# Eight-core block pair: early key weights, fp32 score-weighted rows, and values ahead of a gate

## The chip, the cores and the metric

The program runs on the 8 NeuronCores of one Trainium2 chip, the same code on each with its own 64 of 512 tokens in the second half. The time is that of the device, in microseconds (us), of the slowest core.

## The reference, cut to what matters

Two blocks follow each other on 512 tokens of width 1024: `first_block` (mLSTM, pooling and memory attention, then `w_out`), and `second_block`, in which the change lies.

```python
p = jnp.einsum('btd,de->bte', h, w_in[l]) + b_in[l]
a_u, a_v, q, k, v, r, a_low, g_a, g_b = jnp.split(p, SPLIT_POINTS, axis=-1)
y_a = spatial_gating(a_u, a_v, sg_ln_g[l], sg_ln_b[l], sg_w_s[l], sg_b_s[l])
log_f = jax.nn.log_sigmoid((a_low @ gla_w_gate2[l] + gla_b_gate[l])) / GLA_GATE_TEMP
o = gla_chunked(q, k, v, log_f)                       # 4 heads, keys 128, values 256
o = o * lax.rsqrt(jnp.mean(jnp.square(o), axis=-1, keepdims=True) + LN_EPS)
y_b = (o.reshape(bsz, t, GLA_VAL_DIM) * gla_norm_g[l]) * jax.nn.silu(r)
m = jax.nn.sigmoid(g_a) * y_a + jax.nn.sigmoid(g_b) * y_b
h = layer_norm(DEEPNORM_ALPHA * h + m @ w_out[l], ln1_g[l], ln1_b[l])
f = jnp.square(jax.nn.relu(h @ w_ff1[l])) @ w_ff2[l]
h = layer_norm(DEEPNORM_ALPHA * h + f, ln2_g[l], ln2_b[l])
```

## The kernel before

**The first block** is computed by all cores alike. Its products are split: an operand is written as a high and a low part in fp32r, and `three` (L629 to L631) multiplies high by high, high by low and low by high. ScalarE makes the high part by a copy, VectorE the low one by a subtraction. The last of it is `w_out_products` (L935): output products of four 512-wide pieces, with `turn_row` (L724) between them, which turns the finished rows of x1 into `x1T` banks; ScalarE copies a bank into `act_t_hi` (L1530), VectorE makes `act_t_lo` and frees the bank.

**The second block** works on a core's own 64 tokens. Scores need the keys of all tokens: `keys(h, m)` (L923) is the product for head h and half m of the tokens, by split key weights `k2_w_hi`/`k2_w_lo` (L1538 and `key_weights_lo`). Then come gate logits, the cumulative log decay (`cum_log_f`), decayed keys and queries, and scores: `past_products` for tokens before the own 64, `level_products` for the own ones in 6 levels, whose decays lie in `level_decay`. Instead of values, the scores weigh x1 itself (`weighted_x1`, L1161: 32 sets of three split matmuls, `x1_hi`/`x1_lo` by `scores_t_hi`/`scores_t_lo`), and the result meets the value weights in `gla_values` (L1189), with a term for the bias from the sums of the scores. The gates and inputs `a_u`, `a_v`, `g_a`, `r`, `g_b` and the products `w_out2`, `ff1_0..3`, `ff2_0..3` are `rows_product` (L1052) of fp32 on two halves of 64 rows side by side.

**Weights** of the second block stream as 34 blocks of 2 MB (the last four 1 MB), in the order of `own_list`, on SyncE's queue by `load_own` (L2522), into 11 places of 16 KB a partition (`RING`, by the table `place_of`). A place is filled again when TensorE has used its block; places whose memory holds other tiles first join the ring later. SyncE issues in order, so a wait holds all blocks behind it. Place 5 (`A + 40K`) and place 7 (upper half of `TURNED`, where the low part of turned x1 and later `x1_hi` lie) are two of those.

**What sets the order** is the program of each engine, written out by hand. TensorE's is the list at L1225; the ones of ScalarE and VectorE take the banks in the same order. `full` waits for a bank that TensorE has filled, `drained` for one that was emptied, `take` for a free one. `keep_warm` (L1209) issues matmuls on ones while TensorE would wait. ScalarE's part around the change, at the end of the first block:

```python
act.wait_ge(vo_lo, wo_count(M4))
key_weights_hi(0)
key_weights_hi(1)
act.wait_ge(bias_in, 16 * 2)
act.activation(BIAS_HI[LO:, :], BIAS_RAW[LO:, :], ACT.Copy).then_inc(bias_hi, 1)
...
x1_turned(0)
x1_turned(1)
```

`wo_product(4, ...)` into banks 6 and 7 (key `("wo", 6, 1)` is bank 7) is the product between whose halves `turn_row` of row 0 stands, and `turn_row` of row 1 follows it.

## Time and profile before

| | us |
|---|---|
| median of 3 runs | 543.56 (542.32 to 544.45) |
| the profiled execution | 541.26 |
| its span, slowest cores (6, 4) | 539.3, 539.1 |
| spans of cores 0 and 3 | 536.5, 537.7 |
| spans of cores 1, 2, 5, 7 | 530.0, 528.0, 529.2, 529.3 |
| busy TensorE, VectorE, ScalarE, GpSimd (core 4) | 515.6, 311.4, 227.8, 36.0 |

The span runs from the first to the last instruction of a core; the execution's own time has some 2 us around it. The page shows core 4; the rows of timelines and windows are those of core 6, the slowest, with times from its first instruction. A row of the timeline merges equal instructions; an fp32 matmul leaves two records there, a split one (fp32r) one.

### The profile page before, as it was taken

The numbers are of one execution on the slowest core, as the hardware profiler recorded it, in microseconds if no ns is written. First come the engines' busy times: TensorE is split into PE (matmuls) and PEld (weight loads), VectorE is DVE, ScalarE is ACT, GpSimd is POOL, SyncE is SP. The second block draws the span as 40 slices with busy tenths as digits, with TensorE's granted clock in tenths as the row PEclk, the third lists the DMA queues.
The fourth block names the chain that finished last, engine by engine and source line by source line (L and its number), as shares of the span: only waits on it lengthen the run. The fifth ranks groups of instructions, "written<-read, shape, count | busy, mean of one in ns | idle before, by whom it ended". The sixth has DMA issues, their size and how long they took to land.

```text
span 539.1 us, 6830 instructions; the slowest of 8 cores (528.0 to 539.3 us)
## 1 busy us (share of the span) xinstructions
PE 515.6 (96%) x2769; PEld 382.3 (71%) x2769; DVE 311.4 (58%) x443; ACT 227.8 (42%) x301; POOL 36.0 (7%) x62
## 2 busy tenths in 40 slices
PE   6799999999999999999999999999999999999964
PEld 5786888888888888888888887863766945533321
DVE  2469767787877876677899768555248222300002
ACT  3577557547744316735355346455343210011000
POOL 0033101000000010000000102100001002000000
PEclk9999999999999999999999999999999999999998
DMA  7795677570422221320286667999949999999992
GB/s 187 223 336 223 164 285 188 95 218 3 154 80 79 78 79 33 111 94 23 103 273 193 115 225 239 329 349 324 338 136 311 306 318 337 306 362 337 343 382 84
DMA packets 14271, 112.69 MB, mean 209 GB/s; under 512 B 2076, under 2 KB 2908, under 8 KB 5536
## 3 DMA queue, kind: packets, MB, share of 16 engines
q1 hardware_dynamic: 12080, 101.21, 54.4%
q0 software_dynamic: 1792, 10.76, 10.0%
q8 instruction: 22, 0.36, 0.3%
q10 hardware_dynamic: 368, 0.28, 0.2%
q14 instruction: 9, 0.07, 0.1%
HBM read 111.98 MB, written 0.27 MB: 208 GB/s over the span
## 4 chain that ended last, share of the span: by engine, by line
PE 82%; DMA 11%; DVE 3%; SPq 1%; issue 1%; ACT 1%; POOL 0%; POOLq 0%; DVEq 0%
PE bank L629 19%; PE bank L631 19%; PE bank L630 19%; PE bank L1052 12%; DMA own_w<-in_w_own 6%; DMA w_raw_vm<-in_w_blocks 3%; PE bank L1131 3%; PE bank L724 2%; DMA w_raw<-in_w_blocks 2%; PE bank L840 2%; PE bank L1200 1%; SPq L2527 1%; DVE w_lo L1732 1%; PE bank L1087 1%; PE bank L1214 1%
## 5 line engine op out<-in xcount | busy, mean ns | idle before, releaser
L629 PE MATMUL bank<-act_t_hi,w_hi 128*128 128x512 f32 x224 | 88.0, 393 | 0.0
L631 PE MATMUL bank<-act_t_hi,w_lo 128*128 128x512 f32 x224 | 87.3, 390 | 0.0
L630 PE MATMUL bank<-act_t_lo,w_hi 128*128 128x512 f32 x224 | 87.2, 389 | 0.0
L1732 DVE TENSOR_TENSOR w_lo<-w_raw,w_hi 128x2048 fp32r<-128x2048 f32 (+2 forms) x25 | 46.4, 1864 | 34.5 <-ACT w_hi L1290 23.5
L631 PEld LDWEIGHTS bank<-act_t_hi,w_lo 128*128 128x128 f32 x224 | 42.0, 188 | 8.9
L630 PEld LDWEIGHTS bank<-act_t_lo,w_hi 128*128 128x128 f32 x224 | 42.1, 188 | 8.5
L629 PEld LDWEIGHTS bank<-act_t_hi,w_hi 128*128 128x128 f32 x224 | 42.1, 188 | 8.5
L2403 DVE BATCH_NORM_STATS2 bn<-bank 128x6 f32<-128x512 f32 x2 | 1.4, 700 | 70.0 <-PE bank L1052 70.0
L1290 ACT ACTIVATE w_hi<-w_raw 128x2048 fp32r<-128x2048 f32 (+1 forms) x19 | 33.7, 1773 | 8.4 <-PE bank L631 7.0
L1052 PE MATMUL bank<-own_w,hidden_t 128*64 128x512 f32 x128 | 28.7, 596 | 4.9 <-DMA own_w<-in_w_own 4.9
L1052 PE MATMUL bank<-own_w,h_t 128*64 128x512 f32 x128 | 28.1, 594 | 0.5 <-DVE h_t L2419 0.5
L1052 PE MATMUL bank<-own_w,x_t_chunk 128*64 128x512 f32 x128 | 28.3, 595 | 0.0
L629 PE MATMUL bank<-w_hi,y_left_hi 128*128 128x512 f32 x72 | 28.2, 392 | 0.0
L631 PE MATMUL bank<-w_hi,y_left_lo 128*128 128x512 f32 x72 | 28.1, 390 | 0.0
L630 PE MATMUL bank<-w_lo,y_left_hi 128*128 128x512 f32 x72 | 28.0, 389 | 0.0
L1052 PEld LDWEIGHTS bank<-own_w,hidden_t 128*64 128x64 f32 x128 | 8.9, 137 | 23.3 <-issue 17.3
L1884 DVE SCALAR_TENSOR_TENSOR qk<-bank,vector_columns_sb,qk 128x511 f32<-128x511 f32 (+2 forms) x24 | 17.9, 748 | 8.2 <-ACT qk L1480 7.6
L1052 PEld LDWEIGHTS bank<-own_w,h_t 128*64 128x64 f32 x128 | 9.8, 137 | 16.8 <-issue 16.2
L1052 PEld LDWEIGHTS bank<-own_w,x_t_chunk 128*64 128x64 f32 x128 | 8.8, 137 | 17.0 <-issue 17.0
L1712 ACT ACTIVATE relu_rows<-bank 128x512 f32<-128x512 f32 x4 | 2.4, 598 | 42.6 <-PE bank L1052 42.6
L1501 ACT ACTIVATE y_left_hi<-y 128x1024 fp32r<-128x1024 f32 x9 | 9.4, 1053 | 22.1 <-PE bank L631 16.7
L629 PE MATMUL bank<-act_t_hi,k_w_hi 128*128 128x256 f32 x64 | 18.6, 290 | 0.0
(395 smaller groups left out, 1106.4 us busy)
## 6 DMA issues: line engine op xcount, KB each, us to landing
own_w<-in_w_own SPq DMA_DIRECT2D x30, 2048.0 KB, 19.6
w_raw<-in_w_blocks SPq DMA_DIRECT2D x19, 1024.0 KB, 5.8
w_vo_sums<-in_vo_quadrants POOLq DMA_DIRECT2D x4, 1024.0 KB, 7.9
w_out_sums<-in_wo_quadrants POOLq DMA_DIRECT2D x4, 1024.0 KB, 9.2
own_w<-in_w_own SPq DMA_DIRECT2D x4, 1024.0 KB, 35.4
...
```

What stands on the lines that cost most here:

```text
L629: pe.matmul(dst, lh, rh, start=start, stop=False, skip_group_check=onto)
L630: pe.matmul(dst, lh, rl, start=False, stop=False, skip_group_check=onto)
L631: return pe.matmul(dst, ll, rh, start=False, stop=stop, skip_group_check=onto)
L724: last = pe.transpose(dst[:, tile_of(i)], src(i), IDENT[:, :])
L840: last = pe.matmul(dst[:, c:c + P + 1], PP[h % 2][:, w:w + P], V[:, i, h, :], start=i == 0, stop=i == j)
L1052: last = pe.matmul(dst[half(e), :], x, w[:, kk, 512 * e:512 * e + 512], start=fresh and k == 0, stop=bool(end) and k == KC - 1)
L1087: last = pe.matmul(dst[0:6 * THIN, :], LOW_W[:, k, :], x[:, k, :], start=k == 0 and x is TH, stop=k == KC - 1 and x is TL)
L1131: last = pe.matmul(dst[i][:, :], X1O[:, k, :], w[:, kk, 512 * i:512 * i + 512], start=False, stop=k == KC - 1)
L1290: act.activation(WH[slot_of(n)][:, c0:w], raw_of(n)[:, c0:w], ACT.Copy).then_inc(w_hi, 1)
L1501: act.activation(wo_left(x)[0][:, :, :], wo_left_of(x), ACT.Copy).then_inc(x_hi, 1)
L1732: return dve.tensor_tensor(dst, src, hi.bitcast(f32), ALU.subtract)
L1884: ins = dve.scalar_tensor_tensor(QK[:, c, back:S], b[:, 0:S - back], col(C_CW + 8 * (3 - back) + c), QK[:, c, back:S], ALU.mult, ALU.add)
```

## The change

1. The key weights of heads 0 and 1 move to `A + 40K` and `A + 48K`, those of heads 2 and 3 to `A + 56K` and `A + 64K`. ScalarE waits for bank 7 of the output product before the first of them, and no longer ahead of head 2. The second product of head 1's keys goes ahead of the turned queries and the gate logits.
2. Place 5 joins the ring behind head 1's keys instead of the last key, and place 7 behind the last key instead of weighted x1, each four blocks earlier in the list.
3. The level decays lie in PSUM banks 0, 1 and 7, exponentiated in three pieces and multiplied in six.
4. `weighted_x1` multiplies the fp32 rows of x1 by the fp32 scores, one matmul instead of three. The splits of rows and scores go. The sums are four matmuls into four groups of 32 partitions, and the bias of the values is a tile with four rows set, the rest zero.
5. Values and mixer go ahead of `g_b`, and their weights too. The gate is applied to `o` in halves, the residual goes ahead of `w_out2`, and the ten warm-up matmuls of that place go.
6. Layer norm 1 and both turns (`o`, `ln1_rows`) work in halves; in `row_stats` a copy comes after the two small operations.

```diff
-    for name, c0 in (("a_u", 0), ("a_v", D), ("g_a", low0 + THIN), ("r", 4 * D), ("g_b", low0 + THIN + D), ("v2", 3 * D)):
+    for name, c0 in (("a_u", 0), ("a_v", D), ("g_a", low0 + THIN), ("r", 4 * D), ("v2", 3 * D), ("g_b", low0 + THIN + D)):
...
     KEY_W = [[at(f"k2_w{h}_{s}", [P, KC, P], A + (o + 4 * i) * K1, f32r) for i, s in enumerate(("hi", "lo"))]
-             for h, o in enumerate((56, 64, 40, 48))]
-    X1H = at("x1_hi", [P, TT, D], TURNED + 16 * K1, f32r)
-    X1L = at("x1_lo", [P, TT, D], A, f32r)
-    SCORES_H = at("scores_t_hi", [P, TT, H * OWN], A + 56 * K1, f32r)
-    SCORES_L = at("scores_t_lo", [P, TT, H * OWN], A + 71 * K1, f32r)
+             for h, o in enumerate((40, 48, 56, 64))]
...
-    LEVEL_E = at("level_decay", [P, LEVELS, H, OWN], A + 56 * K1)
...
-    PSUMS = at("score_sums", [1, H * OWN], A + 70 * K1)
+    PSUMS = at("score_sums", [P, H * OWN], A + 70 * K1)
...
-    V_BIAS = at("v_bias_row", [1, 2, GW], A + 66 * K1)
+    V_BIAS = at("v_bias_rows", [P, 2, GW], A + 66 * K1)
...
-        place_of = [9, 8, 0, 1, 3, 2, 4, 9, 0, 1, 3, 2]
+        place_of = [9, 8, 0, 1, 3, 2, 4, 9]
+        EARLY_KEYS = len(place_of)
+        place_of += [5, 0, 1, 3, 2]
         LATE = len(place_of)
-        place_of += [5, 6, 4, 9, 0, 1]
+        place_of += [6, 7, 4, 9, 5, 0]
         LAST_PLACE = len(place_of)
-        place_of += [(7, 10, 3, 2, 5, 6, 4, 9, 0, 1)[(i - LAST_PLACE) % 10] for i in range(LAST_PLACE, len(streams))]
+        place_of += [(10, 1, 3, 2, 6, 7, 4, 9, 5, 0)[(i - LAST_PLACE) % 10] for i in range(LAST_PLACE, len(streams))]
...
+        def level_decay(i):
+
+            return bank[(0, 1, 7)[i]][:, :].rearrange("p (l h t) -> p l h t", l=2, h=H)
...
             def weighted_x1():

-                pe.wait_ge(scores_lo, 1)
-                pe.wait_ge(x1_rows_lo, TT)
+                pe.wait_ge(own_scores, 1)
+                for i in range(2): drained(pe, ("past", i))
                 for c in range(KC):
                     key = ("bt", c // 2)
                     dst = take(c // 2, key) if c % 2 == 0 else bank[c // 2]
                     r = slice(256 * (c % 2), 256 * (c % 2) + 256)
                     for j in range(TT):
-                        last = three(dst[:, r], X1H[:, j, tile_of(c)], X1L[:, j, tile_of(c)], SCORES_H[:, j, :], SCORES_L[:, j, :],
-                                     j == 0, j == TT - 1)
+                        last = pe.matmul(dst[:, r], RES[:, j, tile_of(c)], PT[:, j, :], start=j == 0, stop=j == TT - 1)
                     if c % 2: give(last, key)
                 dst = take(7, "sums")
                 for j in range(TT):
-                    pe.matmul(dst[0:1, 0:H * OWN], ONE[:, :], SCORES_H[:, j, :], start=j == 0, stop=False)
-                    last = pe.matmul(dst[0:1, 0:H * OWN], ONE[:, :], SCORES_L[:, j, :], start=False, stop=j == TT - 1)
+                    last = pe.matmul(dst[32 * j:32 * j + 32, 0:H * OWN], ONES[:, 0:32], PT[:, j, :], start=True, stop=True)
                 give(last, "sums")
...
-                        pe.wait_ge(v_bias_in, 16)
+                        pe.wait_ge(v_bias_in, 16 * TT)
                         for h in order:
-                            pe.matmul(dst[h % 2][half(h // 2), 0:DV], PSUMS[0:1, OWN * h:OWN * h + OWN], V_BIAS[0:1, h // 2, DV * (h % 2):DV * (h % 2) + DV],
+                            pe.matmul(dst[h % 2][half(h // 2), 0:DV], PSUMS[:, OWN * h:OWN * h + OWN], V_BIAS[:, h // 2, DV * (h % 2):DV * (h % 2) + DV],
                                       start=False, stop=False)
...
             queries()
             a_low()
             keys(0, 1)
+            keys(1, 1)
             drained(pe, "q2")
             turn_own(Q_ROWS, 2, 7, "q_t")
             gate_logits()
             rows_product("a_u", 2, own_x, B_AU)
             mixer_values()
-            keys(1, 1)
             for h in (2, 3):
                 for m in range(2): keys(h, m)
             rows_product("g_a", 6, own_x, B_GA)
@@ -1242,18 +1253,22 @@
             weighted_x1()
             pe.wait_ge(u_gated, 1)
             turn_own(AU, 4, 6, "u_t")
+            gla_values()
+            mixer()
             rows_product("g_b", 3, own_x, B_GB)
-            mixer()
-            gla_values()
-            keep_warm(WARM_O, 2)
-            for i in range(2): drained(pe, ("o", i))
-            turn_own(ON, 4, 6, "o_t")
-            rows_product("w_out2", 7, lambda k: when("o_t", m_ready, MT_, k), between=lambda dst: residual(dst, lambda k: X1O[:, k, half(1)]))
+            w_out2 = take(7, "w_out2")
+            residual(w_out2, lambda k: X1O[:, k, half(1)], begin=True)
+            for i in range(2):
+                pe.wait_ge(on_ready, i + 1)
+                turn_half(ON, i, (6, 5)[i], "o_t")
+            rows_product("w_out2", 7, lambda k: when("o_t", m_ready, MT_, k), onto=w_out2, end="w_out2")
             keep_warm(WARM_STATS, 2)
             row_stats(0)
             keep_warm(WARM_NORM, 2)
+            pe.wait_ge(ln1_rows, 1)
+            turn_half(XN1, 0, 1, "h1_t")
             drained(pe, "w_out2")
-            turn_own(XN1, 4, 1, "h1_t")
+            turn_half(XN1, 1, 5, "h1_t")
             for g in range(FF):
                 rows_product(f"ff1_{g}", 2 + g % 2, lambda k: when("h1_t", h1_ready, H1T, k))
...
                 if h == 0:
                     act.wait_ge(own_loaded[place_of[0]], 16)
-                if h == 2:
-                    full(act, ("wo", 0, 1))
+                    full(act, ("wo", 6, 1))
                 act.activation(KEY_W[h][0][:, :, :], ring(0)[:, :, tile_of(h)], ACT.Copy).then_inc(key_w_hi, 1)
...
             keys(0)
+            keys(1)
...
-            keys(1)
             keys(2)
             keys(3)
             act.wait_ge(level_arg, 2 * LEVELS)
-            act.activation(LEVEL_E[:, :, :, :], LEVEL_E[:, :, :, :], ACT.Exp, scale=1 / TEMP).then_inc(level_exp, 1)
-
-            act.wait_ge(x1_done, TT)
-            for j in range(TT):
-                act.activation(X1H[:, j, :], RES[:, j, :], ACT.Copy).then_inc(x1_rows_hi, 1)
+            for i in range(LEVELS // 2):
+                act.activation(level_decay(i), level_decay(i), ACT.Exp, scale=1 / TEMP).then_inc(level_exp, 1)
...
-            act.wait_ge(own_scores, 1)
-            for i in range(2): drained(act, ("past", i))
-            act.activation(SCORES_H[:, :, :], PT[:, :, :], ACT.Copy).then_inc(scores_hi, 1)
-
...
-            b = full(act, "g_b")
-            ins = act.activation(GB[:, :], b[:, :], ACT.Sigmoid)
-            free(ins, "g_b")
             for i in range(2):
                 b = full(act, ("o", i))
                 act.activation(ON[:, 256 * i:256 * i + 256], b[:, 0:DV], ACT.Square, scale=1 / 16,
                                accum_out=OSQ[:, i:i + 1]).then_inc(o_squared, 1)
+            b = full(act, "g_b")
+            act.activation(GB[:, 0:DV], b[:, 0:DV], ACT.Sigmoid).then_inc(gb_sigmoid, 1)
+            free(act.activation(GB[:, DV:], b[:, DV:], ACT.Sigmoid), "g_b")
...
-            dve.wait_ge(level_exp, 1)
-
-            for n, (to, src) in enumerate(((LEVEL_K, K2[:, :, LAST]), (LEVEL_Q, QO[:, :, :]))):
-                if n: dve.wait_ge(level_qk, n)
-                dve.tensor_tensor(to[:, :, :, :], LEVEL_E[:, :, :, :], src.unsqueeze(1).to_broadcast([P, LEVELS, H, OWN]),
-                                  ALU.mult).then_inc(level_qk, 1)
+            for to, src in ((LEVEL_K, K2[:, :, LAST]), (LEVEL_Q, QO[:, :, :])):
+                for i in range(LEVELS // 2):
+                    dve.wait_ge(level_exp, i + 1)
+                    dve.tensor_tensor(to[:, 2 * i:2 * i + 2, :, :], level_decay(i), src.unsqueeze(1).to_broadcast([P, 2, H, OWN]),
+                                      ALU.mult).then_inc(level_qk, 1)
...
-            for i in range(2): drained(dve, ("past", i))
-            dve.wait_ge(scores_hi, 1)
-            lower(SCORES_L[:, :, :], PT[:, :, :], SCORES_H[:, :, :]).then_inc(scores_lo, 1)
-            x1_rows_lower(TT - 1)
...
-            drained(dve, "r")
-            drained(dve, "g_b")
-            link(dve.tensor_tensor(R[:, :], R[:, :], GB[:, :], ALU.mult))
...
+            drained(dve, "r")
             dve.wait_ge(rstd_done, R_O)
             for i in range(2):
                 b, c = full(dve, ("o", i)), slice(256 * i, 256 * i + 256)
                 ins = dve.scalar_tensor_tensor(ON[:, c], b[:, 0:DV], OSQ[:, 2 + i:3 + i], R[:, c], ALU.mult, ALU.mult)
                 free(ins, ("o", i))
-            b = full(dve, "o_t")
+            for i in range(2): drained(dve, ("o", i))
+            for i in range(2):
+                c = slice(256 * i, 256 * i + 256)
+                if i == 0:
+                    dve.wait_ge(gb_sigmoid, 1)
+                else:
+                    drained(dve, "g_b")
+                dve.tensor_tensor(ON[:, c], ON[:, c], GB[:, c], ALU.mult).then_inc(on_ready, 1)
...
-                free(dve.tensor_copy(STAT[:, 0:2], s[:, 0:2]), ("stats", n))
+                link(dve.tensor_tensor(STAT[:, 2:3], MV[:, 0:1], s[:, 0:1], ALU.subtract))
+                dve.scalar_tensor_tensor(STAT[:, 1:2], STAT[:, 2:3], STAT[:, 2:3], s[:, 1:2], ALU.mult, ALU.add).then_inc(row_var, 1)
+                free(dve.tensor_copy(STAT[:, 0:1], s[:, 0:1]), ("stats", n))
                 drained(dve, ("stats", n))
-                link(dve.tensor_tensor(STAT[:, 2:3], MV[:, 0:1], STAT[:, 0:1], ALU.subtract))
...
-            ins = dve.tensor_scalar(XN1[:, :], b[:, :], STAT[:, 0:1], RST[:, 0:1], ALU.subtract, ALU.mult)
+            for i in range(2):
+                c = slice(256 * i, 256 * i + 256)
+                ins = dve.tensor_scalar(XN1[:, c], b[:, c], STAT[:, 0:1], RST[:, 0:1], ALU.subtract, ALU.mult)
+                if i == 0: ins.then_inc(ln1_rows, 1)
             free(ins, "w_out2")
-            b = full(dve, "h1_t")
             for k in range(KC):
-                dve.tensor_scalar(H1T[:, k, :], turned_rows(b)[:, k // 4, k % 4, :], col(C_L1G + k), col(C_L1B + k),
+                b = full(dve, ("h1_t", k // 2 % 2))
+                dve.tensor_scalar(H1T[:, k, :], half_turned(b, k), col(C_L1G + k), col(C_L1B + k),
...
-            pool.dma_start(V_BIAS[:, :, :], a["bias_rows"][2 * B_V:2 * B_V + 2, :].unsqueeze(0)).then_inc(v_bias_in, 16)
+            pool.memset(V_BIAS[:, :, :], 0.0).then_inc(v_bias_zero, 1)
+            pool.wait_ge(v_bias_zero, 1)
+            for j in range(TT):
+                pool.dma_start(V_BIAS[32 * j:32 * j + 1, :, :], a["bias_rows"][2 * B_V:2 * B_V + 2, :].unsqueeze(0)).then_inc(v_bias_in, 16)
...
-            for i in range(7, LATE): load_own(i)
+            for i in range(7, EARLY_KEYS): load_own(i)
+            full(sp, ("k2", 1))
+            for i in range(EARLY_KEYS, LATE): load_own(i)
```

ScalarE at the end of the first block, before (`k_w_hi` are the high parts of the key weights, `own_w` the raw ones, `bank` a PSUM bank; the waits of an instruction stand behind it):

```order
L1575 ACTIVATE a_low_w_hi_lo_thrice<-thin_w_raw 128x24x16 [waits w_vo_lo,thin_in]
L1538 ACTIVATE k_w_hi<-own_w_172 128x1024 [waits own_w_loaded9,w_vo_lo]
L1538 ACTIVATE k_w_hi<-own_w_172 128x1024
L1580 ACTIVATE bias_rows_hi<-bias_rows_raw 16x512 [waits bias_rows_in]
L1581 ACTIVATE bias_rows_hi_lo<-bias_rows_raw 32x512
L1584 ACTIVATE gate_w_hi<-gate_w_raw 32x512 [waits gate2_w_in]
L1584 ACTIVATE gate_w_hi_hi_lo<-gate_w_raw 64x512
L1530 ACTIVATE act_t_hi<-bank 128x4x128 [waits bank_full2]
```

and with the change:

```order
L1589 ACTIVATE a_low_w_hi_lo_thrice<-thin_w_raw 128x24x16 [waits w_vo_lo,thin_in]
L1552 ACTIVATE k_w_hi<-own_w_172 128x1024 [waits bank_full7,own_w_loaded9,w_vo_lo]
L1552 ACTIVATE k_w_hi<-own_w_172 128x1024
L1594 ACTIVATE bias_rows_hi<-bias_rows_raw 16x512 [waits bias_rows_in]
L1595 ACTIVATE bias_rows_hi_lo<-bias_rows_raw 32x512
L1598 ACTIVATE gate_w_hi<-gate_w_raw 32x512 [waits gate2_w_in]
L1598 ACTIVATE gate_w_hi_hi_lo<-gate_w_raw 64x512
L1545 ACTIVATE act_t_hi<-bank 128x4x128 [waits bank_full2]
```

The rows are in the same order; the first `k_w_hi` has got a wait for bank 7.

TensorE from the values (`score_weighted_x_t`, here still behind `g_b`) to the first product with `m_t`, before:

```order
L1200 MATMUL bank<-own_w_168,score_weighted_x_t 64x256 [waits bank_free7,bank_free0,bank_free3,bank_free1,bank_free2,own_w_loaded5]
L1200 MATMUL bank<-own_w_168,score_weighted_x_t 64x256 x15
L1207 MATMUL bank<-v_bias_row,score_sums 64x256 [waits v_bias_row_in]
L1207 MATMUL bank<-v_bias_row,score_sums 64x256 x3
L1200 MATMUL bank<-own_w_169,score_weighted_x_t 64x256 [waits own_w_loaded6]
L1200 MATMUL bank<-own_w_169,score_weighted_x_t 64x256 x15
L1214 MATMUL bank<-ones 128x128 [waits bank_free2]
L1214 MATMUL bank<-ones 128x128 x9
L1117 MATMUL bank<-ident,o_gated_rows 128x128 [waits bank_free6,bank_free1,bank_free0]
L1117 MATMUL bank<-ident,o_gated_rows 128x128 x3
L1052 MATMUL bank<-own_w_167,m_t 64x512 [waits m_t,own_w_loaded4,bank_free7]
```

and with the change, from `g_b` (`half_picks`, `x_t_chunk`), ahead of which values and mixer now stand:

```order
L1043 MATMUL bank<-bias_rows_hi_lo,half_picks 128x512 [waits bank_free3]
L1058 MATMUL bank<-own_w_165,x_t_chunk 64x512 [waits own_w_loaded2]
L1058 MATMUL bank<-own_w_165,x_t_chunk 64x512 x7
L1058 MATMUL bank<-own_w_169,x_t_chunk 64x512 [waits own_w_loaded6]
L1058 MATMUL bank<-own_w_169,x_t_chunk 64x512 x7
L1079 MATMUL bank<-alpha_ident,x_t_chunk 64x128 [waits alpha_ident_set,bank_free7]
L1079 MATMUL bank<-alpha_ident,x_t_chunk 64x128 x7
L1130 MATMUL bank<-ident,o_gated_rows 128x128 [waits bank_free6,o_gated_half]
L1130 MATMUL bank<-ident,o_gated_rows 128x128
L1130 MATMUL bank<-ident,o_gated_rows 128x128 [waits bank_free5,o_gated_half]
L1130 MATMUL bank<-ident,o_gated_rows 128x128
L1058 MATMUL bank<-own_w_170,m_t 64x512 [waits m_t,own_w_loaded7]
```

Between the values and `m_t` now stands `g_b`, the residual (`alpha_ident`) ahead of the turn, the turn is in two, and the warm-up matmuls are gone.

## Rows read from the trace of the kernel before

**Rows 1.** The page's 40 slices of 13.5 us: DMA engines' busy share in tenths

```profile
DMA  7795677570422221320286667999949999999992
```

**Rows 2.** Timeline of TensorE, 504 to 533 us: start us, us, engine, line, [idle <-releaser]

```profile
505.47 7.04 PE L1052 MATMUL bank<-own_w,hidden_t 128*64 128x512 f32 x32
514.67 3.65 PE L1052 MATMUL bank<-own_w,hidden_t 128*64 128x512 f32 x16 [2.17 <-DMA own_w<-in_w_own]
...
530.35 1.94 PE L1052 MATMUL bank<-own_w,hidden_t 128*64 128x512 f32 x8 [0.51 <-DMA own_w<-in_w_own]
```

**Rows 3.** SyncE's weight issues (starts, issue to landing), then windows: last column GB/s

```profile
L2522 SPq DMA_DIRECT2D own_w<-in_w_own x1: 328/328/328, 382.8 to 382.8; - x1
...
DMA to landing us min/median/max: 10.1/10.1/10.1
...
L2522 SPq DMA_DIRECT2D own_w<-in_w_own x2: 328/374/420, 397.2 to 397.6; - x2
...
DMA to landing us min/median/max: 10.8/14.4/18.0
...
392.90:399.00 6.10, 6.10 (x45) 4.85 (x45) 0.90 (x1) 1.81 (x2) 0.00 (x0) 1.00 0.16 27
399.00:530.00 131.00, 124.51 (x767) 63.40 (x762) 30.76 (x49) 19.60 (x31) 5.54 (x11) 1.00 0.98 328
```

**Rows 4.** Timeline of TensorE, 333 to 335 us

```profile
333.41 0.39 PE L631 MATMUL bank<-w_hi,y_left_lo 128*128 128x512 f32 x1
334.31 1.16 PE L724 MATMUL bank<-ident,residual 128*128 128x128 f32 x8 [0.52 <-DVE act_t_lo L1732]
```

**Rows 5.** Timeline of ScalarE, 325 to 331 us

```profile
325.29 2.00 ACT L1538 ACTIVATE k_w_hi<-own_w 128x1024 fp32r<-128x1024 f32 x2
327.82 0.63 ACT L1580 ACTIVATE bias_rows_hi<-bias_rows_raw 16x512 fp32r<-16x512 f32 x1 [0.54 <-DMA bias_rows_raw<-in_bias_rows]
...
330.63 1.09 ACT L1530 ACTIVATE act_t_hi<-bank 128x512 fp32r<-128x512 f32 x2 [0.21 <-PE bank L724]
```

**Rows 6.** Timeline of VectorE, 331 to 334 us

```profile
331.89 0.68 DVE L1732 TENSOR_TENSOR gate_w_hi_hi_lo<-gate_w_raw,gate_w_hi 32x512 fp32r<-32x512 f32 x1
...
333.49 1.27 DVE L1732 TENSOR_TENSOR act_t_lo<-bank,act_t_hi 128x512 fp32r<-128x512 f32 x2
```

**Rows 7.** Windows: us, busy PE, PEld, DVE, ACT, POOL, PEclk, DMA share, GB/s

```profile
7.10:10.20 3.10, 0.00 (x0) 0.00 (x0) 1.29 (x3) 1.27 (x4) 0.00 (x0) 1.00 0.95 243
...
11.60:18.30 6.70, 5.40 (x26) 5.14 (x25) 3.33 (x4) 3.02 (x4) 0.00 (x0) 0.50 0.99 228
```

**Rows 8.** Timeline of TensorE, 14 us, matmuls of 256 columns

```profile
14.16 0.41 PE L629 MATMUL bank<-mem_t_hi,w_hi 128*128 128x256 f32 x1
14.37 0.41 PE L630 MATMUL bank<-mem_t_lo,w_hi 128*128 128x256 f32 x1
```

**Rows 9.** Timeline of TensorE, rows by line, and windows of weighted x1 and its sums

```profile
348.76 3.67 PE L1109 MATMUL bank<-own_w,x_t_chunk 128*64 128x256 f32 x32
...
368.76 14.00 PE L1131 MATMUL bank<-own_w,x_t_chunk 128*128 128x512 f32 x32
...
418.82:430.41 11.59, 11.59 (x97) 11.56 (x98) 1.19 (x2) 2.41 (x4) 0.00 (x0) 1.00 1.00 299
430.41:431.32 0.91, 0.91 (x10) 0.69 (x8) 0.69 (x1) 0.00 (x0) 0.00 (x0) 1.00 0.96 234
```

**Rows 10.** Timeline of TensorE and VectorE, 450 to 459 us

```profile
450.35 2.50 PE L1214 MATMUL bank<-ones 128*128 128x128 f32 x20
...
454.13 3.65 PE L1052 MATMUL bank<-own_w,m_t 128*64 128x512 f32 x16 [0.47 <-DVE m_t L2397]
457.59 1.07 PE L1073 MATMUL bank<-alpha_ident,x_t_chunk 128*64 128x128 f32 x16
...
452.06 0.88 DVE L2392 SCALAR_TENSOR_TENSOR o_gated_rows<-bank,o_mean_square_rstd,r_silu_rows 128x256 f32<-128x256 f32 x2 [6.16 <-POOL o_mean_square_rstd L2444]
```

**Rows 11.** Window from the end of `w_out2` to the first `ff1` matmul

```profile
462.09:467.26 5.17, 4.43 (x38) 4.03 (x37) 2.72 (x8) 0.00 (x0) 0.75 (x2) 1.00 1.02 303
```

More of the change, by code:

```diff
@@ L389, in two_blocks @@
         own_turned, x1_hi = sem("x1_t_chunk"), sem("x1_t_hi")
-        x1_rows_hi, x1_rows_lo, scores_hi, scores_lo = (sem(s) for s in ("x1_rows_hi", "x1_rows_lo", "scores_t_hi", "scores_t_lo"))
-        v_bias_in = sem("v_bias_row_in")
+        v_bias_in, v_bias_zero = sem("v_bias_row_in"), sem("v_bias_zeros_set")
         zeros_set, bias_in, bias_hi, bias_lo = (sem("bias_rows_" + s) for s in ("zeros_set", "in", "hi", "lo"))
@@ L397, in two_blocks @@
         v_var, vhat_done, u_gated, o_squared, m_ready = (sem(s) for s in ("sg_v_var", "v_hat", "u_gated", "o_squared", "m_t"))
+        gb_sigmoid, on_ready = sem("gate_b_half_sigmoid"), sem("o_gated_half")
+        ln1_rows = sem("ln1_rows_first_half")
         half_var, row_var, h1_ready, h2_done = sem("half_row_mean_var"), sem("row_var"), sem("h1_t"), sem("h2_done")
@@ L590, in when_done, with half_turned @@
         def when_done(key, ready, k):
-            return (ready, 1) if k < KC - 1 else (bank_free[turn[key][0]], 1)
+            return (bank_free[turn[key, k // 2 % 2][0]], 1) if k in (5, 7) else (ready, 1)
+        def half_turned(b, k):
+            return b[:, 0:256].rearrange("p (j e t) -> p e j t", e=2, t=OWN)[:, k // 4, k % 2, :]
         def turned_rows(b):
@@ L1060, in when, with residual @@
             def when(key, ready, x, k):
-                if k < KC - 1:
-                    pe.wait_ge(ready, k + 1)
+                if k in (5, 7):
+                    drained(pe, (key, k // 2 % 2))
                 else:
-                    drained(pe, key)
+                    pe.wait_ge(ready, min(k + 1, 6))
                 return x[:, k, :]
-            def residual(dst, x):
+            def residual(dst, x, begin=False):
                 pe.wait_ge(alpha_set, 1)
@@ L1072, in residual @@
                     for e in range(2):
-                        pe.matmul(dst[half(e), tile_of(j)], x(4 * e + j), ALPHA_I[:, :], start=False, stop=False)
+                        pe.matmul(dst[half(e), tile_of(j)], x(4 * e + j), ALPHA_I[:, :], start=begin and j == 0, stop=False)
             def own_x(k):
@@ L1118, in turn_own, with turn_half @@
                 give(last, key)
+            def turn_half(src, i, b, key):
+                dst = take(b, (key, i))
+                for j in range(2):
+                    last = pe.transpose(dst[:, tile_of(j)], src[:, tile_of(2 * i + j)], IDENT[:, :])
+                give(last, (key, i))
             def mixer_values():
@@ L1148, in level_products @@
             def level_products():
-                pe.wait_ge(level_qk, 2)
+                pe.wait_ge(level_qk, LEVELS)
                 for l in range(LEVELS + 1):
@@ L1698, in _ @@
             b = full(act, "sums")
[L1699 removed]
+            ins = act.activation(PSUMS[:, :], b[:, 0:H * OWN], ACT.Copy)
             free(ins, "sums")
[L1701 to L1703 removed]
             for i in range(2):
@@ L2335, in _ @@
             dve.tensor_scalar(VH[:, :], VH[:, :], MV[:, 0:1], RST[:, 0:1], ALU.subtract, ALU.mult).then_inc(vhat_done, 1)
-            def x1_rows_lower(j):
-                dve.wait_ge(x1_rows_hi, j + 1)
-                lower(X1L[:, j, :], RES[:, j, :], X1H[:, j, :]).then_inc(x1_rows_lo, 1)
-            for j in range(TT - 1): x1_rows_lower(j)
             dve.wait_ge(k_decayed, 1)
@@ L2393, in _ @@
                 free(ins, ("o", i))
-            b = full(dve, "o_t")
+            for i in range(2): drained(dve, ("o", i))
[6 more added lines that the diff above has]
+                dve.tensor_tensor(ON[:, c], ON[:, c], GB[:, c], ALU.mult).then_inc(on_ready, 1)
             drained(dve, "u_t")
             for k in range(KC):
-                dve.scalar_tensor_tensor(MT_[:, k, :], turned_rows(b)[:, k // 4, k % 4, :], col(C_GN + k), YA[:, k, :],
+                b = full(dve, ("o_t", k // 2 % 2))
+                dve.scalar_tensor_tensor(MT_[:, k, :], half_turned(b, k), col(C_GN + k), YA[:, k, :],
                                          ALU.mult, ALU.add).then_inc(*when_done("o_t", m_ready, k))
@@ L2500, in _ @@
             rstd(OSQ[:, 2:4], OSQ[:, 0:2], 2, 1.0, LN_EPS)
-            drained(pool, "o_t")
+            drained(pool, ("o_t", 1))
             for to, name in ((L2G, "ln2_g_2"), (L2B, "ln2_b_2")):
```

4 lines of the change are left out of this document (1 added, 3 removed).

## The prediction

> **What bounds the kernel now.** I read the page's slices first. The DMA engines run at nine tenths or more from slice 26 on, with one hole in slice 30 [rows 1]. The change touches the second block, from 325 us on, so I went there stage by stage, on the slowest core.
>
> Its end is bound by weights. The last three quarters of the last product, `ff2`, start at 505.47 us and end at 532.29 (530.35 + 1.94), 26.8 us, though three quarters at 7.04 us each are 21.1 us of work; the 5.7 us between are TensorE waiting for `own_w` blocks [rows 2]. These come in one queue, 2 MB each, and from 399 us to 530 us that queue never rests: 328 GB/s, or 6.4 us a block [rows 3]. The hole in front of it is where it lost time: the block issued at 382.8 us landed at 392.9, the next two were issued at 397.2 and 397.6, when the last key product let go of its place, and landed at 408.0 and 415.6 [rows 3]. In the hole the queue moved 27 GB/s. So there are two chains to the same end: TensorE's own work, which may grow by 5.7 us before it costs anything, and the weight stream, which has to come earlier for anything to be won.
>
> **The change, part by part.** Positive is later, on TensorE.
>
> *Key weights of heads 0 and 1 move to the place of two earlier weight tiles.* They now lie where the last output block of the first part has its split weights. So ScalarE waits for the bank that closes that product before it makes head 0's high part. Now it makes both at 325.29 us, long before [rows 5]. That bank is full when the matmul of 333.41 ends, 333.8 us [rows 4]. Behind this wait on ScalarE stand, in program order, the two high parts (2.0 us), four small splits of bias and gate weights (from 327.82 to 330.42, the 0.21 us of idle before 330.63; 2.6 us) and then the copy `act_t_hi` of the first turned rows [rows 5]. VectorE needs that copy for `act_t_lo`, and the next turn on TensorE, at 334.31, waits for `act_t_lo`; nothing else is in TensorE's order before it. Worked out: ScalarE 333.85 + 2.0 + 2.6 = 338.5, its gate split is ready at 337.9. VectorE then needs 1.6 us from its gate split to `act_t_lo` (331.89 to 333.49 [rows 6]): 339.55. TensorE's turn follows 0.8 us after that now (333.49 to 334.31): 340.4. Instead of 334.3 that is **+6.1 us**, and TensorE is idle for 6.6 us. The cover that hid these splits before was the product at 325 to 333 us; it is on the wrong side of the wait now.
>
> *The clock behind it.* In this trace TensorE stood idle from 7.1 to 10.2 us, and from 11.6 to 18.3 its granted clock was 0.50, 1.2 GHz [rows 7]. At that level a matmul of 256 columns comes every 0.21 us [rows 8], at full rate every 0.12 (96 of them in 11.59 us [rows 9]), so half-rate time costs 0.47 of itself. An idle stretch twice as long should end the same way. If the low level lasts as long as it did there, 6.8 us, and begins inside the idle stretch, it costs between 0.7 us (1.5 us of it over work) and 3.3 (all of it over work). I take **+2.5**, near the upper end, since eight cores draw and the slowest counts.
>
> *Head 1's second key product* goes ahead of the gate logits: same matmuls, zero. Everything between is 3 us later, and its weights landed long before.
>
> *Weighted x1 in fp32 instead of three split products.* Before: 11.6 us, and 0.9 us for the sums [rows 9]. The splits on ScalarE and VectorE go; they were hidden by the product `r` but for 0.3 us. After: 32 fp32 matmuls of 128 by 128 on 256 columns. The 16 of 512 columns at line 1131 took 14.0 us [rows 9], and 32 of half the columns take the same: 14.1. That is **+2.2**. Sums: four fp32 matmuls into four column groups of 32. Two groups of 64 run side by side now (16 matmuls of 256 columns in 3.67 us, line 1109 [rows 9]), where one alone is 0.44. One after another they would take 1.75, all at once 0.45; I take pairs, as in the row, 0.9: **0.0**, with -0.45 and +0.85 as ends. The Trainium skill ("TensorEngine Tiling", Overview) gives up to 4x for a dimension of 32 or less; by it the sums would take 0.45 us and the total would be 0.45 lower. No row here has four groups at once.
>
> *Values ahead of g_b.* Between the last values product and the first with `m_t` there are 3.8 us of warm-up matmuls, turn and waits (450.35 to 454.13), and 0.9 us of alpha products inside the next product [rows 10]: 4.7 us. After, `g_b` covers the squares, the root and the scaling; exposed behind it are half a sigmoid and half a product (two pieces of 256 columns; VectorE's took 0.44 each [rows 10]), a turn of two blocks (0.3), the first piece of `m_t` (0.45) and handovers, with the alpha products beside them: 1.9 us. **-2.75**; ends 0 (all of it exposed) and -3.5. The bias of the values now needs a cleared tile and four transfers instead of one. Their issue starts when the scores are done, some 18 us before their use; at zero. If that cover were gone, the values product would wait for them on TensorE.
>
> *First layer norm in two halves, a copy off its chain.* This stretch is 5.17 us [rows 11]. Half the rows instead of all (0.4), a turn of two ahead of the other, and the small copy moved back; the warm-up matmuls eat some of it: **-0.65**, ends 0 and -1.
>
> *Level decays in PSUM, multiplied in six pieces:* beside `g_a`, off the path; zero.
>
> Sum on TensorE: 6.1 + 2.5 + 2.2 + 0 - 2.75 - 0.65 = **+7.4 us**. The first 5.7 are taken from the waits for weights, which leaves +1.7.
>
> *The ring.* Two places join earlier, so the hole should close. But the blocks that wait for the first part's last product, and all issues that follow TensorE's progress, move with the stall. The issue that waits for the last key product comes at 397.2 + 8.6 = 405.8. Before, it was that of the stream's block 12 (counted from 0), now it is block 13, as one more block has gone ahead of it. At the 10.8 us from issue to landing of that row it lands at 416.6, where block 13 landed at 415.6 before. So the stream comes +1.0 us, not earlier, and its last block 1.0 later, at 531.3; the 1.94 us of work behind it would end at 533.2. TensorE's own chain ends at 532.3 + 1.7 = 534.0. TensorE is last by 0.8 us, and the waits for weights are nearly gone.
>
> The profiled execution took 541.26 us, span 539.3; with +1.7 it gives 543.0. The median of the runs shown is 543.56, 2.3 above that execution; with the same +1.7 it is **545.2 us**, no change within 0.5% (2.7 us), which is about what a measurement of this kernel can tell.
>
> **The rivals.**
> *The wait is free (faster).* If ScalarE passes the new wait without holding TensorE up, 8.6 us of the sum go. TensorE's chain is then at -1.2 and would have 6.9 us more to give, but now only if the stream keeps up: block 13 would be issued at 397.2 onto an empty queue instead of behind block 12, and land near 408 instead of 415.6, 7.6 earlier. Both chains allow about -6.9: 536.6 us. For it speaks the hole, which the new places are there to close; against it the program order, in which I find no way around. Chance 0.13.
> *The clock stays low for twice as long (slower).* Place: from 340.4 us through the last output product and the keys. Twice 6.8 us at half rate costs 6.4 instead of 2.5: +5.6, 549.2 us. It decides from 7.4 us of half-rate work on (3.5 us lost, where the total passes +2.7). For it: two short waits of TensorE stood in the low stretch of 11.6 to 18.3, and the turns behind the stall wait again. Chance 0.17.
> *The values order wins nothing.* If the chain behind `g_b` is as long as the one it replaces, +2.75: 548.0 us. Chance 0.10.
>
> Forecast as above: 0.60. Faster by over 0.5% is the first rival, 0.13; slower the other two, 0.27. The range reaches over both slower cases and takes in the bounds of the unknowns (clock 0.7, sums -0.45, and the stream's floor below it): 541 to 549.
>
> **What would show it.** An idle stretch of TensorE of 6 to 7 us near 334 us, ended by `act_t_lo` (or by ScalarE behind it), with the granted clock at 0.5 behind it; 32 fp32 matmuls in about 14 us at weighted x1; less than 2.5 us between `g_b` and `w_out2`; waits for `own_w` at the end below 2 us in sum. No idle stretch there, or a first key split before 330 us, would show the main step wrong; waits for `own_w` still over 4 us would show that the stream and not TensorE sets the end.

## The result, and the profile after

The changed kernel takes 546.1 us at the median of 22 executions (before, beside them: 544.54), 1.0032 of the kernel before with a 95% interval of 1.0019 to 1.0044: +1.7 us, no change by the bound of 0.5%. Some executions of any kernel, such as that of 610.2 us here, are slow ones, with a lower granted clock on the cores of a die, and the ratios leave them out. The profiled execution took 546.22 us, its slowest core (4) 544.0. It stands 5.0 us above the profiled execution of before and so overstates the difference; the last comparison below has both kernels' traces from one chip.

The stall is there. ScalarE, then VectorE, then TensorE, 331 to 353 us on core 4, where the bank closes 1.2 us later on the core's clock than in the rows of before; start us, us, engine, line:

```profile
335.16 2.00 ACT L1552 ACTIVATE k_w_hi<-own_w 128x1024 fp32r<-128x1024 f32 x2 [8.54 <-PE bank L637]
...
339.68 1.05 ACT L1545 ACTIVATE act_t_hi<-bank 128x512 fp32r<-128x512 f32 x2
```

```profile
336.25 1.23 DVE L1740 TENSOR_TENSOR k_w_lo<-own_w,k_w_hi 128x1024 fp32r<-128x1024 f32 x1 [5.18 <-ACT k_w_hi L1552]
...
341.00 1.27 DVE L1740 TENSOR_TENSOR act_t_lo<-bank,act_t_hi 128x512 fp32r<-128x512 f32 x2
```

```profile
331.24 1.04 PE L730 MATMUL bank<-ident,residual 128*128 128x128 f32 x8
341.82 1.94 PE L730 MATMUL bank<-ident,residual 128*128 128x128 f32 x8 [6.78 <-DVE act_t_lo L1740]
352.90 1.03 PE L730 MATMUL bank<-ident,residual 128*128 128x128 f32 x8
```

ScalarE makes the key splits when the bank is full and not at 325 us [rows 5]; four small splits stand between them and `act_t_hi`; the turn waits for `act_t_lo`, idle 6.78 us. All eight cores show 6.78. The clock behind it, in windows of core 4 (us, busy PE, PEld, DVE, ACT, POOL, PEclk, DMA share, GB/s):

```profile
338.80:345.63 6.83, 3.81 (x13) 3.42 (x14) 6.40 (x13) 3.11 (x6) 0.00 (x0) 0.50 1.00 427
345.63:352.90 7.27, 7.27 (x44) 6.44 (x43) 3.26 (x4) 2.30 (x4) 1.26 (x4) 1.00 0.29 78
```

Granted 0.50, 1.2 GHz: it fell inside the idle stretch, and 3.81 us of the low level lie over work; from the second to the third turn core 4 takes 11.08 us where it took 9.36 before, so half-rate work cost 0.45 of itself. On six cores the low level lasts 6.83 us, on two (0 and 6) 10.24.

Weighted x1, its sums, the values, `g_b`, the turn of `o` and the first layer norm, TensorE's timeline of core 4:

```profile
427.87 14.08 PE L1183 MATMUL bank<-scores_t,residual 128*128 128x256 f32 x64
441.88 0.64 PE L1187 MATMUL bank<-scores_t,ones 128*32 128x256 f32 x8
442.45 0.66 PE L1123 MATMUL bank<-ident,u_gelu_rows 128*128 128x128 f32 x4
...
461.55 1.04 PE L1079 MATMUL bank<-alpha_ident,x_t_chunk 128*64 128x128 f32 x16
462.76 0.77 PE L1130 MATMUL bank<-ident,o_gated_rows 128*128 128x128 f32 x4 [0.17 <-DVE o_gated_rows L2394]
463.74 7.09 PE L1058 MATMUL bank<-own_w,m_t 128*64 128x512 f32 x32 [0.20 <-DVE m_t L2398]
470.75 1.38 PE L1225 MATMUL bank<-ones 128*128 128x128 f32 x10
...
475.37 13.95 PE L1058 MATMUL bank<-own_w,h_t 128*64 128x512 f32 x64
```

From start to start: weighted x1 14.01 us (before 11.59 [rows 9]), sums 0.57 (0.91), residual to `m_t` 2.19 (4.65 with the alpha products, [rows 10]), layer norm 4.62 (5.17 [rows 11]).

The stream: SyncE's issues of blocks 12 and 13 with their landings, the window between the landings of block 13 and the last, and TensorE's waits at the end, core 4:

```profile
L2529 SPq DMA_DIRECT2D own_w<-in_w_own x1: 328/328/328, 394.9 to 394.9; - x1
...
DMA to landing us min/median/max: 11.2/11.2/11.2
...
L2529 SPq DMA_DIRECT2D own_w<-in_w_own x2: 328/381/434, 406.6 to 406.9; - x2
...
DMA to landing us min/median/max: 9.6/13.2/16.8
```

```profile
416.20:535.20 119.00, 116.08 (x670) 58.38 (x669) 19.54 (x41) 14.33 (x26) 7.96 (x15) 1.00 0.96 323
```

```profile
PE bank L1058 <- DMA own_w<-in_w_own: 2.1, 3, 1.3
```

and the same two views of before, core 6:

```profile
415.50:530.30 114.80, 108.01 (x635) 53.78 (x631) 16.03 (x36) 13.57 (x22) 5.49 (x11) 1.00 0.97 329
...
PE bank L1052 <- DMA own_w<-in_w_own: 5.2, 4, 2.2
```

The page's slices show the same, against [rows 1]:

```profile
DMA  7895676570322221320297759698979999999991
```

Slice 30 has gone from four tenths to seven, and slice 26, behind the stall, is down to six.

The hole is smaller: one more block (12) lands in it, at 406.1, block 13 at 416.2 (before 408.0 and 415.5 [rows 3]). Waits for weights are 2.1 us instead of 5.2. But the last 20 blocks need 119.0 us, where those of before took 114.8. The last block lands at 535.2 us, 1.98 us before `ff2` ends; so it is on seven of the eight cores. The stream ends the changed kernel, as it ended the one before.

### The profile page after: what moved, and what is told of

Its sections match the earlier page's. It is cut to its first block, busy times and chain, and to the rows that moved or that the text cites. A ratio compares the mean times of both kernels' runs of the same rounds, so it can differ in the third digit from the quotient of the medians.

```text
span 544.0 us, 6732 instructions; the slowest of 8 cores (532.5 to 544.0 us)
## 1 busy us (share of the span) xinstructions
PE 517.7 (95%) x2717; PEld 383.8 (71%) x2717; DVE 306.1 (56%) x444; ACT 223.5 (41%) x299; POOL 38.5 (7%) x66
## 4 chain that ended last, share of the span: by engine, by line
PE 83%; DMA 10%; DVE 2%; SPq 1%; ACT 1%; issue 0%; POOLq 0%; POOL 0%; DVEq 0%; ACTq 0%
PE bank L635 18%; PE bank L637 18%; PE bank L636 18%; PE bank L1058 12%; DMA own_w<-in_w_own 6%; DMA w_raw_vm<-in_w_blocks 3%; PE bank L1183 3%; PE bank L1144 3%; PE bank L730 2%; DMA w_raw<-in_w_blocks 2%; PE bank L846 2%; PE bank L1211 1%; SPq L2534 1%; DVE w_lo L1740 1%; PE bank L1093 1%; PE bank L1115 1%
```

## The experiments

Cores begin the second block up to 12 us apart, so stages are compared from the first turned row (`turn_row` of row 0, 331.24 above). In both pairs of traces of the kernel before and the changed one, four cores turn it at 329 to 332 us ("late" below) and four at 321 to 325 ("early"). The table is worked out from each core's TensorE timeline as starts less starts, a mean over eight cores; the last stage ends with `ff2`, "waits" are the gaps over 0.25 us in it.

| us | turn 0 to 1 | to turn 2 | to u_t | to ff1 | to the end | waits | sum |
|---|---|---|---|---|---|---|---|
| before | 4.32 | 9.36 | 87.65 | 35.93 | 63.5 | 3.6 | 200.8 |
| e9, before again | 4.31 | 9.35 | 87.65 | 35.93 | 63.6 | 3.4 | 200.8 |
| changed | 10.58 | 11.42 | 89.55 | 32.95 | 60.6 | 1.2 | 205.1 |
| e10, changed again | 10.58 | 11.59 | 89.55 | 32.94 | 60.0 | 0.7 | 204.7 |
| e1, reordered | 3.65 | 9.23 | 89.54 | 32.94 | 61.3 | 1.6 | 196.7 |
| e12, reordered again | 3.65 | 9.23 | 89.55 | 32.92 | 59.9 | 0.6 | 195.2 |
| e2, wait alone | 10.58 | 11.42 | 87.65 | 35.93 | 63.7 | 3.5 | 209.3 |
| e3, old ring | 3.65 | 9.23 | 89.55 | 32.92 | 65.9 | 4.9 | 201.3 |
| e4, 54 matmuls | 15.70 | 9.22 | 89.55 | 32.92 | 60.1 | 0.8 | 207.5 |
| e6, 28 matmuls | 10.58 | 9.35 | 89.55 | 32.92 | 60.6 | 1.1 | 203.0 |
| e11, 28 again | 10.58 | 9.35 | 89.55 | 32.92 | 60.9 | 1.3 | 203.3 |
| e5, extra work | 10.58 | 11.53 | 89.55 | 34.98 | 59.0 | 0.0 | 205.6 |
| e8, reordered, extra | 3.65 | 9.23 | 89.55 | 34.98 | 59.0 | 0.0 | 196.4 |
| e7, fp32 on before | 4.31 | 9.36 | 90.64 | 36.00 | 59.5 | 0.2 | 199.8 |

**Splits behind the turned rows.** VectorE's `key_weights_lo(0)` moves the same way, ahead of `x1_lower(1)`:

```diff
                 act.wait_ge(vo_lo, wo_count(M4))
-                key_weights_hi(0)
-                key_weights_hi(1)
...
                 x1_turned(0)
+                key_weights_hi(0)
                 x1_turned(1)
+                key_weights_hi(1)
```

> The changed kernel, with the key splits of heads 0 and 1 moved behind the bias and gate splits and the first turned rows, on ScalarE and VectorE alike; nothing else differs. Theory (the stall costs everything that the rest wins): TensorE's idle stretch near 335 us falls from 6.8 us to under 1, the low clock behind it goes, and the last key product ends 8 us earlier than in the changed kernel. The block that waits for it is issued 8 us earlier, onto a queue that never ran dry, and the last block lands 6 to 7 us before the kernel before's. Time about 537.5 us, ratio to the kernel before 0.987. Rival (the end is set by the rate at which the eight cores' weights come at all): idle stretch gone in the same way, but the blocks land within 1 us of where they do in the kernel before, waits for own_w at the end of over 6 us, ratio 0.997 to 1.000.

Measured: 538.08 us, ratio 0.9876 (0.9847 to 0.9905). The turn waits for nothing (core 4, TensorE):

```profile
329.43 1.04 PE L730 MATMUL bank<-ident,residual 128*128 128x128 f32 x8
333.07 1.04 PE L730 MATMUL bank<-ident,residual 128*128 128x128 f32 x8
342.31 1.04 PE L730 MATMUL bank<-ident,residual 128*128 128x128 f32 x8
```

The theory holds: 1.24% below the kernel before, where one wait in the wrong place had hidden all of it. A part of the expectation is missed: counted from the first turned row, the last block lands 4.1 us earlier than before as a mean over the cores (5.7 in e12), not 6 to 7.

**The wait alone, in the kernel before.**

```diff
                 if h == 0:
                     act.wait_ge(own_loaded[place_of[0]], 16)
+                    full(act, ("wo", 6, 1))
```

> The kernel before, with nothing but the wait for bank 7 ahead of head 0's high part. Theory: idle stretch of 6.3 to 6.8 us, about 1.8 us of lost clock behind it, all key products 8 us later, and since the queue has its hole there already and the issue behind the last key product moves with it, the blocks land some 8 us later up to the end: ratio 1.012 to 1.015 (551 to 552 us). Rival (TensorE's slack of 5.7 us at the end takes most of it): 8 less 5.7, ratio 1.004 (547 us).

Measured: 551.67 us, ratio 1.0137 (1.0110 to 1.0165), +7.5 us. The turn waits as in the changed kernel (core 2):

```profile
342.31 1.94 PE L724 MATMUL bank<-ident,residual 128*128 128x128 f32 x8 [6.78 <-DVE act_t_lo L1733]
```

The waits for `own_w` stay (3.5 us), so the slack at the end pays for none of the stall: the blocks move with TensorE, since their issue waits for it. The rival falls.

**Reordered, with the old places.** The three lists of `place_of` and their order as before, the rest as in the first, with SyncE's wait for head 1's keys ahead of block 8.

```diff
         place_of = [9, 8, 0, 1, 3, 2, 4, 9]
         EARLY_KEYS = len(place_of)
-        place_of += [5, 0, 1, 3, 2]
+        place_of += [0, 1, 3, 2]
         LATE = len(place_of)
-        place_of += [6, 7, 4, 9, 5, 0]
+        place_of += [5, 6, 4, 9, 0, 1]
```

> As the first kernel (splits behind the turned rows), but with the places of the kernel before: 5 joins behind the last key product, 7 behind weighted x1. Theory (without the early places the stream is what it was, and the end follows the stream): hole of some 15 us between two landings near 395 us, last block where the kernel before has it, waits for own_w at the end of 6 us or more, ratio 0.998 to 1.001. Rival (it is TensorE's work that wins, not the ring): ratio within 0.003 of the first kernel's.

Measured: 543.16 us, ratio 0.9980 (0.9963 to 0.9997). TensorE reaches `ff1` as early as in e1, and waits 4.9 us for weights behind it (6 or more had been expected). Counted from the first turned row, block 13 lands after 81.9 us as a mean, in e1 after 76.3, before after 82.5; the last block lands after 199.3 us, before after 198.8. So the early places, by filling the hole, are worth 1.0% (0.9980 to 0.9876), TensorE's own savings 0.2% without them. Those savings were not run one by one: what the order of the values and the layer norm give is read from the trace alone.

**Work in the stall.** The same edit with 54 and, later, 28 matmuls:

```diff
+                pe.wait_ge(bank_free[4], uses[4])
+                for _ in range(54):
+                    pe.matmul(bank[4][:, 0:P], ONES[:, :], ONES[:, :], start=True, stop=True)
                 turn_row("x1T", x1_done, 1)
```

> The changed kernel with 54 matmuls of ones on a free bank (about 6.3 us) ahead of the turn that stalls, so that TensorE works through the stall. Theory (the idle stretch makes the low clock, and the low clock costs 1.8 us of the 8): the granted clock stays at 1.0 there, TensorE leaves the stall at the same time and the third turn comes 1.8 us earlier than in the changed kernel; time 1.5 to 1.8 us below it, ratio to the kernel before 1.000. Rival (the clock falls for the work of the stretch, not for its idleness, or costs nothing at the end): clock at 0.5 there all the same or the time unchanged at 1.003.

> The changed kernel with 28 instead of 54 matmuls of ones in the stall: in the run with 54 they took 12.2 us (0.226 each, an fp32 matmul being two records) and so ended 5.4 us after the stall would have; 28 take 6.3 us and fit. Theory (the idle stretch lowers the clock, which costs 1.8 us): granted clock 1.0 from 325 to 360 us, third turn 1.7 to 1.8 us earlier than in the changed kernel against the closing of bank 7, blocks behind the last key product the same earlier, ratio to the kernel before 1.000. Rival: the time stays at 1.003, since the end does not follow the keys.

With 54: 548.72 us, ratio 1.0075 (1.0050 to 1.0101), slower than the changed kernel. I had sized them wrongly, 0.113 us a matmul, which is that of one of its two records:

```profile
335.21 12.22 PE L969 MATMUL bank<-ones 128*128 128x128 f32 x108
347.27 1.04 PE L730 MATMUL bank<-ident,residual 128*128 128x128 f32 x8
```

They outlast the stall by 5.1 us. But the clock stayed at 1.0, and turn 1 to 2 took 9.22 us. With 28 the work fits (core 2):

```profile
335.30 6.41 PE L969 MATMUL bank<-ones 128*128 128x128 f32 x56
342.24 1.16 PE L730 MATMUL bank<-ident,residual 128*128 128x128 f32 x8 [0.53 <-DVE act_t_lo L1743]
351.58 1.04 PE L730 MATMUL bank<-ident,residual 128*128 128x128 f32 x8
```

and its clock is full throughout, in the window of 325 to 360 us, where that of the changed kernel's core 4 is 0.90 as a mean:

```profile
325.00:360.00 35.00, 34.47 (x236) 30.01 (x234) 20.01 (x28) 15.88 (x27) 4.36 (x9) 1.00 0.78 280
```

Measured 542.69 us, ratio 1.0027 (1.0007 to 1.0046), beside a kernel before at 541.23; that is the rival's number, and not the 1.000 expected. The third turn comes 2.1 us sooner after the second than in the changed kernel: that is the clock's cost. Whether the time follows can only be read with both kernels on one chip, as below.

**Extra work near the end**, in the changed and in the reordered kernel:

```diff
+            keep_warm(10, 2)
             for i in range(2):
                 pe.wait_ge(on_ready, i + 1)
                 turn_half(ON, i, (6, 5)[i], "o_t")
```

> The changed kernel with 10 warm-up matmuls (20 records, 2.3 us at the 0.113 us that one takes in the trace) ahead of the turn of o, work on TensorE's path and nothing else. Theory (TensorE and the stream are level at the end: the four late cores of the changed kernel's trace wait 0.8 to 2.4 us for own_w in all): cores with long waits absorb it, those with short ones move by 1.4 us, time +1.0 to +1.6 us over the changed kernel, ratio to the kernel before about 1.006. Rival A (TensorE alone sets the end): +2.3 us, 1.0075. Rival B (the stream alone): no change, 1.003.

> The reordered kernel with the same 10 warm-up matmuls on TensorE's path. Theory (with the stall gone the stream and TensorE are level again, since both came 7 to 8 us earlier): +0.5 to +1.6 us over the reordered kernel, ratio to the kernel before 0.989 to 0.991. Rival A (TensorE alone sets the end): +2.3 us, 0.992. Rival B (the stream alone): 0.9876 again.

Measured: e5 546.26 us, 1.0098 (1.0071 to 1.0125); e8 536.25 us, 0.9919 (0.9896 to 0.9943). e5's ratio lies above even rival A's and e8's on it, but their kernel before took 541.23 us, 3.4 less than in the first four runs, and as times they are no longer than those of the kernels without the extra work (546.1 and 538.1). So these ratios decide nothing (and the times were taken on different chips), and the traces are read instead. No core waits for weights any more; e8's eight sums are all 196.4 or 196.5, TensorE's own time alone. The work is 2.04 us, and the sum of e5 is 0.5 above the changed kernel's, that of e8 0.3 below e1's and 1.2 above e12's: the waits took the rest. That is less than the 1.0 to 1.6 us expected of e5; e8's expected 0.5 to 1.6 fits beside e12 and not beside e1. TensorE's own end, 59.0 us behind `ff1`, shows what weights still cost: 1.1 to 1.7 us in the changed kernel, 4.5 in the kernel before.

**fp32 rows alone, in the kernel before.** Splits of rows and scores left out, and

```diff
-                        last = three(dst[:, r], X1H[:, j, tile_of(c)], X1L[:, j, tile_of(c)], SCORES_H[:, j, :], SCORES_L[:, j, :],
-                                     j == 0, j == TT - 1)
+                        last = pe.matmul(dst[:, r], RES[:, j, tile_of(c)], PT[:, j, :], start=j == 0, stop=j == TT - 1)
...
+                    last = pe.matmul(dst[0:1, 0:H * OWN], ONES[:, 0:1], PT[:, j, :], start=j == 0, stop=j == TT - 1)
```

> The kernel before with weighted x1 in fp32 off the rows and scores themselves, its splits gone, and the sums as four fp32 matmuls into one partition instead of four groups of 32. Theory: weighted x1 14.0 us instead of 11.6, sums 1.75 us instead of 0.9 (so the four groups of the changed kernel, 0.57 us, did run side by side), 3.0 us more on TensorE less 0.3 of idle ahead of it, all of it taken from the waits for own_w at the end, which fall from 5 to about 2.3: ratio 0.999 to 1.001. Rival (TensorE's work adds up at the end): +2.9 us, 1.005.

Measured: 542.25 us, ratio 1.0027 (1.0007 to 1.0047). TensorE's timeline (core 4):

```profile
419.96 14.08 PE L1170 MATMUL bank<-scores_t,residual 128*128 128x256 f32 x64
433.97 1.89 PE L1174 MATMUL bank<-scores_t,ones 128*1 128x256 f32 x8
435.79 0.66 PE L1117 MATMUL bank<-ident,u_gelu_rows 128*128 128x128 f32 x4
```

14.01 us as expected; sums 1.82 in one partition against 0.57 in four groups. TensorE has 3.0 us more, the waits fall from 3.6 to 0.2, and the time rises by 1.5 us (0.4 to 2.5), between the two expectations: half is absorbed. The waits had been expected to fall to 2.3 us only. (Its trace has a smaller sum than the first one of before, 199.8, as the last 20 blocks came in 113.4 us on its late cores, against 114.6.)

**Four kernels on one chip.** The last four run the kernel before, the changed one, the one with 28 matmuls and the reordered one as they were.

> The kernel before once more, for a trace of the same chip as the next three. Read as TensorE's time from the first turned row (near 330 us on the late cores, 322 on the early ones) to the end of ff2, which leaves the cores' different starts out: 200.8 us as a mean over eight cores in its first trace. Theory (the end is the later of two chains, and only the weights' one differs from chip to chip): that mean again between 199 and 202 with 2 to 5 us of waits for own_w; ratio 1.000.

> The changed kernel once more, on the same chip. Theory: 205.1 us from the first turned row to the end of ff2 as in its first trace (TensorE's own part of it does not change with the chip), so the ratio is 1.003 where the kernel before takes 544.5 us and up to 1.009 where it takes 541. Rival (the difference between the chips touches both kernels alike): 1.003 whatever the kernel before takes.

> The changed kernel with the 28 matmuls in the stall once more, now beside the changed kernel on one chip. Theory (low clock costs 1.3 to 2.6 us between the second and the third turn, and the end follows it): 1.7 to 2.2 us below the changed kernel, 0.996 to 0.997 of it. Rival (lost in the stream's wait): within 0.5 us of it.

> The changed kernel with the key splits behind the turned rows once more, beside the changed kernel on one chip. Theory: 8 us below the changed kernel (the stall's 6.9 with the turn's own gain, and 1.7 of clock, less what the weights hold back), 0.984 to 0.987 of it; 196 to 197 us from the first turned row to the end of ff2. Rival (the weights' rate holds most of it back): 4 us or less below the changed kernel.

| | us | ratio to before (95%) |
|---|---|---|
| e9, before | 543.42 | 1.0000 (0.9988 to 1.0012) |
| e10, changed | 545.68 | 1.0042 (1.0028 to 1.0056) |
| e11, 28 matmuls | 543.15 | 0.9996 (0.9985 to 1.0008) |
| e12, reordered | 537.32 | 0.9872 (0.9845 to 0.9899) |

Holding the clock up in the stall gives back 2.5 us (expected 1.7 to 2.2), more than the 1.4 by which the mean sums differ, and closing the stall 8.4 (expected 8). With them falls the rival by which the end does not follow the keys. In these traces the slowest core's sum goes from 202.2 (core 1 of before) to 204.7 us (core 2 of the changed kernel), +2.5, as the times do (+2.3). That the ratio hangs on the chip is likely: the changed kernel took 546.1 and 545.7 us, the kernel before 541.2 to 544.7 in the four comparisons. It was not tried on a chip where the kernel before takes 541, and the rival's 1.003 lies within e10's interval, so it is not shown. The reordered kernel is the best of all here, 0.9876 and 0.9872.

## Why the prediction came out, point by point

- **The stall, +6.1.** Measured +6.26 on every core, by the chain as written: splits behind bank 7, four small ones, `act_t_hi`, `act_t_lo`. e1 shows the order to be the cause, e2 that it costs as much without the rest of the change.
- **The clock, +2.5.** Right in kind (e4 and e6 take the low level away by giving TensorE work, e6 with the stall left as long), and a little large: 2.06 and 2.24 us as means, 1.3 to 2.7 by core. The low stretch began inside the idle one, which spared part of it. The price of 0.47 does not follow from the 0.21 and 0.12 us beside it, which give 0.43; core 4 shows 0.45.
- **Weighted x1, +2.2, and sums, 0.0.** 14.01 us against 14.1; sums 0.57, so -0.34. That is near the 0.45 of all four groups at once, where I had taken pairs. The Trainium skill's "up to 4x" ("TensorEngine Tiling", Overview) was the nearer one: 1.82 to 0.57 us is 3.2 times.
- **Values ahead of `g_b`, -2.75, and the layer norm, -0.65.** -2.46 and -0.55; together with what lies between -2.98.
- **TensorE to `ff1`, +7.4.** +7.25 in the first pair of traces, +7.42 in the second.
- **What the waits absorb, 5.7: this step failed.** They gave back 2.9 and 3.5 us as means, and 3.2 from the slowest core of before (65.0 us from `ff1` to the end) to that of the first changed trace (61.8). I took the waits of the one slowest core; the mean of eight is 4.5 (63.5 less 59.0), and they don't go to zero, for the second chain did not stay put.
- **The stream, +1.0: this failed as well.** On the late cores block 13 was forecast within 1.5 us: from the first turned row it lands after 85.5 us before (core 6) and after 85.0 with the change (core 4). Behind it I let the old pace run on, 114.8 us for 20 blocks. It took 119.0, and over the four late cores 114.6 in both traces of before, 118.1 and 116.9 in those of the changed kernel. So the last block comes 3.7 and 2.5 us later on the slowest cores, and the weights end last, by 2.8 us on core 4 (61.8 less 59.0), where TensorE was to be last by 0.8. Why the pace fell stays open. It fell on the late cores alone: the four early ones take 118.1 and 118.4 us for the 20 blocks before, 117.8 and 117.9 with the change. There it is block 13 that comes later, by 4.7 and 5.3 us, from 80 us behind the first turned row to 85. Before, then, early cores had it 5 us ahead of late ones, and late ones streamed faster behind it; with the change both are alike. A forecast from one late core could not see that. e3, which has the old places but the new list, shows 116.8 on its late cores, so the early places aren't needed for it; e2 and e7, on the kernel before, 114.4 and 113.4.
- **The total, +1.7.** Measured +1.7 and +2.3. That the forecast of the time fits so well is in part luck, as its last two steps were off: the sums rose by 3.9 to 4.3 us as means over cores. The slowest core's rose by 3.6 in the first pair of traces and by 2.5 in the pair from one chip. The waits for weights were to be below 2 us: they are 1.2 and 0.7 as means, 2.1 on the slowest core.
- **The rivals.** The free wait would have been worth -6.9 us by my count; with the stall gone the kernel gains 6.8 and 7.0 (1.24% and 1.28%). The low clock did last longer on some cores (10.24 us), but it began earlier in the idle stretch there, 4.4 and 4.8 us ahead of its end against 3.0 on core 4, and cost 2.7 us at most, not 6.4. The order of the values did win.
